# A hybrid decoder layer on eight cores: when work is issued around the attention units, and which buffers it uses

### What is the reference?

```python
a = rms_norm(x, mix_norm_g)
u, q, k, v = split(a @ w_in)                      # 512 channels each
# mixer A: 4 groups of 128 channels, windows 2/4/8/16
pooled = causal_mean(u, window) - u
A = (pooled @ pool_w[g]) * pool_scale
# mixer B: 8 heads of 64, q and k normalised over the head;
# for (window, dilation) in (128,1), (512,4), (2048,16):
#   p = exp(q k^T + bias) over the window; acc += p v; den += sum p
B = acc / den
h = x + concat(A, B) @ w_out
y = h + relu(rms_norm(h, mlp_norm_g) @ w_up)**2 @ w_down
```

### Which lines change?

- `vs`, in which v gathers ahead of its store, gets a second buffer for blocks 0 to 7, in space that later holds the operands of attention.
- Delays in `pend` are counted in pairs of units once attention runs: one `tick` for each pair, none for each group. The pooled groups get delays of their own.
- Blocks 7 to 11 are projected in `LAST_ORDER`, u last. The loads of the first pair of heads are issued inside block 7, only 6 groups run ahead of attention (16 before), and the other 58 are spread to unit 160.
- First weights and residual are loaded at unit 155 (before: behind the join at 166) into space of the projection weights and of `aT`; join and load of mixed channels are both at unit 186. The ring has 12 tiles instead of 14, and the tiles of the MLP lie in another order.
- Copies of weights: 5 in blocks 4 to 6, 10 between units 4 and 130, 3 at 206, 222 and 238.
- x is squared on ScalarE for all blocks (before: GpSimd for 8 to 11).

```diff
@@ -21,7 +21,7 @@
 NEG = -30000.0
 DILS = (1, 4, 16)
 POOLW = (2, 4, 8, 16)
-NW = 14
+NW = 12
 
 
 
@@ -138,6 +138,15 @@
         P.add("WF", what=what, kt=kt, n=P.bump("ws_" + what))
 
 
+POOL_GROUPS = (1, 2, 2, 3, 5, 4, 6, 4, 5, 6, 7, 8, 9, 11, 10, 12)
+POOL_PAIRS = (1, 1, 1, 2, 3, 2, 3, 2, 3, 3, 3, 3, 5, 6, 5, 6)
+
+
+def vs_buffer(b):
+
+    return b % 2 if b < 8 else 0
+
+
 def proj_group(P, pend, b, what, e):
 
     own = b >= 4
@@ -151,28 +160,33 @@
     elif what == "u":
         if own and e == 0:
             P.bump("u_carry")
+    if what == "v":
+        k["vs_free"] = P.total.get("vst%d" % vs_buffer(b), 0)
     P.add("G", **k)
     if what in ("q", "k"):
         pend.append([1, lambda: square_qk(P, k)])
-        pend.append([3, lambda: finish_qk(P, k)])
+        pend.append([2 if P.n.get("pairs") else 3, lambda: finish_qk(P, k)])
     elif what == "v" and e == 3:
-        P.bump("vst", 16)
+        vb = vs_buffer(b)
+        P.bump("vst%d" % vb, 16)
         uses = [(s["bank"], s["use"]) for s in P.steps if s["kind"] == "G" and s["b"] == b and s["what"] == "v"]
-        P.add("VS", b=b, uses=uses)
+        P.add("VS", b=b, vb=vb, uses=uses)
     elif what == "u" and e == 3 and own:
         uses = [(s["bank"], s["use"]) for s in P.steps if s["kind"] == "G" and s["b"] == b and s["what"] == "u"]
-        pend.append([1, lambda: window_a(P, b, 0, uses)])
-        pend.append([2, lambda: window_b(P, b, 0, 0)])
-        pend.append([2, lambda: window_b(P, b, 0, 1)])
+        late = POOL_PAIRS if P.n.get("pairs") else POOL_GROUPS
+        at = iter(late)
+        pend.append([next(at), lambda: window_a(P, b, 0, uses)])
+        pend.append([next(at), lambda: window_b(P, b, 0, 0)])
+        pend.append([next(at), lambda: window_b(P, b, 0, 1)])
         for g in range(2):
-            pend.append([3 + g, lambda g=g: pool_out(P, b, g)])
-            pend.append([4 + g, lambda g=g: pool_mix(P, b, g)])
-        pend.append([4, lambda: window_a(P, b, 1, uses)])
+            pend.append([next(at), lambda g=g: pool_out(P, b, g)])
+            pend.append([next(at), lambda g=g: pool_mix(P, b, g)])
+        pend.append([next(at), lambda: window_a(P, b, 1, uses)])
         for o in range(4):
-            pend.append([5 + o, lambda o=o: window_b(P, b, 1, o)])
+            pend.append([next(at), lambda o=o: window_b(P, b, 1, o)])
         for g in range(2, 4):
-            pend.append([7 + g, lambda g=g: pool_out(P, b, g)])
-            pend.append([8 + g, lambda g=g: pool_mix(P, b, g)])
+            pend.append([next(at), lambda g=g: pool_out(P, b, g)])
+            pend.append([next(at), lambda g=g: pool_mix(P, b, g)])
 
 
 def square_qk(P, k):
@@ -234,7 +248,7 @@
 
 def block_thunks(P, pend, b, sq_next):
 
-    order = LAST_ORDER if b >= 10 else OWN_ORDER if b >= 4 else (["u0", "u1", "u2", "u3"] if b == 3 else []) + (HALO_ORDER if b else FIRST_ORDER)
+    order = LAST_ORDER if b >= 7 else OWN_ORDER if b >= 4 else (["u0", "u1", "u2", "u3"] if b == 3 else []) + (HALO_ORDER if b else FIRST_ORDER)
     n = len(order)
     at = {}
 
@@ -260,7 +274,8 @@
         proj_group(P, pend, b, order[i][0], int(order[i][1]))
         for f in at.get(i, ()):
             f()
-        tick(pend)
+        if not P.n.get("pairs"):
+            tick(pend)
         if i == n - 1:
             P.n["mm_end%d" % b] = P.total["mm"]
     return [lambda i=i: thunk(i) for i in range(n)]
@@ -329,15 +344,15 @@
         k["stores"] = {n: P.total[n] for n in ("zst0", "zst1", "zst2", "zst3", "zst4")}
     elif kind == "VL2":
         P.bump("vl2", 32)
-        k["stores"] = {"vst": P.total["vst"]}
+        k["stores"] = {n: P.total[n] for n in ("vst0", "vst1")}
     else:
         P.bump("vl1_%d" % (k["g"] + 1), 32)
-        k["stores"] = {"vst": P.total["vst"]}
+        k["stores"] = {n: P.total[n] for n in ("vst0", "vst1")}
     P.add(kind, **k)
 
 
 PROJ_SEMS = ("x_ld0 x_ld1 x_ld2 x_sq_act x_sq_pool x_on x_rs x_dg x_rt mm u_carry u_pool u_edge u_mm ust0 ust1 w_a w_b "
-             "z_sq k_bones k_rs z_mul_q z_mul_k zst0 zst1 zst2 zst3 zst4 vst").split()
+             "z_sq k_bones k_rs z_mul_q z_mul_k zst0 zst1 zst2 zst3 zst4 vst0 vst1").split()
 
 
 def attention(P, pend, loads, fill, conv_at):
@@ -377,7 +391,7 @@
                         P.bump("y_mul")
                         P.bump("yst%d" % (y % 2), 16)
                         P.add("OY", pair=H // 2, j=j, c=c, g=g, y=y, on=on)
-                    pend.append([2, ex])
+                    pend.append([1, ex])
             for ld in [x for x in loads if x[0] <= i + 1 and (x[2]["c"] == 1 or P.n.get("kv_end"))]:
                 loads.remove(ld)
                 emit_load(P, ld[1], ld[2])
@@ -495,39 +509,43 @@
                 table_first(P)
     tab = [lambda pw=pw: table_load(P, pw) for pw in range(6)]
     tab += [lambda pw=pw, hg=hg: table_exp(P, pw, hg) for pw in range(6) for hg in range(2)]
+    loads = [ld for c in (1, 2) for j in range(4) for ld in pair_loads(P, c, j)]
     for b in range(4, 8):
-        for i, t in enumerate(block_thunks(P, pend, b, "act" if b < 7 else "pool")):
+        for i, t in enumerate(block_thunks(P, pend, b, "act")):
             t()
-            if tab and i % 3 == 1:
+            if tab and i % 2 == 1:
                 tab.pop(0)()
-            if i == 12 and b in (5, 7):
+            if (b, i) in ((4, 8), (5, 2), (5, 10), (6, 2), (6, 10)):
                 convert(P)
-    for t in tab:
-        t()
-    while pend:
-        tick(pend)
-    loads = [ld for c in (1, 2) for j in range(4) for ld in pair_loads(P, c, j)]
-    for ld in [x for x in loads if x[0] == 0]:
-        loads.remove(ld)
-        emit_load(P, ld[1], ld[2])
-    P.banks = [b for b in P.banks if b < 2]
+            if b == 7 and i == 14:
+                assert not tab
+                for ld in [x for x in loads if x[0] == 0]:
+                    loads.remove(ld)
+                    emit_load(P, ld[1], ld[2])
+
     def kv_end():
         P.n["kv_end"] = 1
 
+    def early():
+        P.add("EARLY", mm=P.total["mm"], x_on=P.total["x_on"])
+        first_weights(P)
+        load_resid(P, 0)
+
     def joined():
         P.join(PROJ_SEMS)
-        first_weights(P)
-        load_resid(P, 0)
-
-    proj = [t for b in range(8, 12) for t in block_thunks(P, pend, b, "pool")]
-    for t in proj[:16]:
+        load_mix(P, 0)
+
+    proj = [t for b in range(8, 12) for t in block_thunks(P, pend, b, "act")]
+    for t in proj[:6]:
         t()
+    P.banks = [b for b in P.banks if b < 2]
+    P.n["pairs"] = 1
     items = [lambda it=it: mlp_item(P, it) for it in ITEMS]
     cut = ITEMS.index(("u", 3, 20, 0))
-    fill = spread(proj[16:], 0, 152)
-    fill += [(150, kv_end), (166, joined), (186, lambda: load_mix(P, 0))] + spread(items[:cut], 190, 386)
+    fill = spread(proj[6:], 0, 160)
+    fill += [(154, kv_end), (155, early), (186, joined)] + spread(items[:cut], 190, 386)
     fill.sort(key=lambda x: x[0])
-    attention(P, pend, loads, fill, tuple(range(6, 134, 16)) + tuple(range(136, 216, 10)))
+    attention(P, pend, loads, fill, tuple(range(4, 144, 14)) + (206, 222, 238))
     P.banks += [2, 3]
     for t in items[cut:]:
         t()
@@ -616,7 +634,7 @@
     zs = [A.take(1024) for _ in range(5)]
     diag = A.take(2048, F32).rearrange("p (e t) -> p e t", e=4)
     identf = A.take(512, F32)
-    vs = A.take(6144).rearrange("p (j r d) -> p j r d", j=4, r=4)
+    vs = [A.take(6144).rearrange("p (j r d) -> p j r d", j=4, r=4)]
     ub = A.take(8448, F32).rearrange("p (g r c) -> p g r c", g=4, r=4)
     ubf = ub.rearrange("p g r c -> p g (r c)")
     l1 = A.take(4224, F32).rearrange("p (g r c) -> p g r c", g=2, r=4)
@@ -645,13 +663,16 @@
     fs = T.take(6144, F32)[0:8, :]
     rb = T.take(32, F32)[0:32, :]
     wst = [T.take(16384, F32).rearrange("p (k e) -> p k e", k=8) for _ in range(2)]
+    vs.append(T.take(6144).rearrange("p (j r d) -> p j r d", j=4, r=4))
+    T.at = mark + 26656
     hk = [T.take(4096, F32).rearrange("p (h q) -> p h q", h=8) for _ in range(6)]
 
     C = Carver()
+    cT = C.take(8192).rearrange("p (k t) -> p k t", k=8)
     wring = [C.take(2048).rearrange("p (k c) -> p k c", k=8) for _ in range(NW)]
-    cT = C.take(8192).rearrange("p (k t) -> p k t", k=8)
+    assert C.at == 32768
+    hT = [C.take(16384, F32).rearrange("p (m t) -> p m t", m=8) for _ in range(2)]
     ffT = C.take(32768).rearrange("p (f t) -> p f t", f=32)
-    hT = [C.take(16384, F32).rearrange("p (m t) -> p m t", m=8) for _ in range(2)]
     mixb = C.take(8192).rearrange("p (k t) -> p k t", k=8)
     rl = [C.take(2048, F32) for _ in range(2)]
     rstc = C.take(2048, F32)
@@ -998,15 +1019,16 @@
                 elif what == "v":
                     ew.wait_ge(S["x_rt"], b + 1)
                     ew.wait_ge(S["mm"], k["mm"] + 1)
-                    if b and ei == 0:
-                        ew.wait_ge(S["vst"], 16 * b)
-                    if ei == 0 and b == 0:
+                    vb = vs_buffer(b)
```

(20 more changed lines are left out.)

### What did one profiled run look like?

One profiled execution on the slowest core, in us unless ns is written; L12 is line 12 of the kernel. 1 busy time (PEld: TensorE's weight loads), 2 busy tenths in 40 slices (PEclk: granted clock), 3 DMA queues, 4 the chain that ended last, 5 costly groups with the idle time before them and its releaser, 6 DMA issues.

```text
span 1881.5 us, 32844 instructions; the slowest of 8 cores (1861.3 to 1881.5 us)
## 1 busy us (share of the span) xinstructions
PE 1648.3 (88%) x10806; PEld 865.3 (46%) x10806; DVE 776.5 (41%) x1241; ACT 690.0 (37%) x1157; POOL 219.2 (12%) x194
## 2 busy tenths in 40 slices
PE   4688897766777673999999999999999999999999
PEld 1233342444454461555555555555444444444444
DVE  2346665454564451543444445345233232232331
ACT  3345653435555451543244344334112122031120
POOL 2122364222221110001001001001000000000000
PEclk8889998878998986999999999999999999999999
DMA  8637438325362687867567466546666576666553
GB/s 175 165 80 172 109 94 212 88 48 163 66 174 63 141 161 213 231 172 218 151 199 232 139 217 194 147 151 181 189 215 179 165 220 186 181 200 188 175 159 109
DMA packets 171553, 306.67 MB, mean 163 GB/s; under 512 B 34928, under 2 KB 79088, under 8 KB 168512
## 3 DMA queue, kind: packets, MB, share of 16 engines
q1 hardware_dynamic: 164944, 272.61, 48.0%
q0 software_dynamic: 5280, 31.61, 10.7%
q10 hardware_dynamic: 1168, 0.36, 0.1%
HBM read 290.98 MB, written 64.01 MB: 189 GB/s over the span
## 4 chain that ended last, share of the span: by engine, by line
PE 76%; DMA 7%; DVE 6%; issue 4%; ACT 3%; POOL 2%; SPq 1%; DVEq 0%; ACTq 0%; POOLq 0%
PE ps L835 23%; PE ps L844 23%; PE ps L742 10%; PE ps L820 6%; PE ps L778 5%; DMA vsc<-arena 4%; PE ps L805 3%; DMA mixs<-arena 2%; DVE arena L1076 1%; DVE arena L1015 1%; PE ps L811 1%; PE ps L809 1%; POOL arena L1161 1%; DMA arena<-xT 1%; PE ps L715 1%
## 5 line engine op out<-in xcount | busy, mean ns | idle before, releaser
L844 PE MATMUL ps<-arena 128*128 128x512 bf16 x2048 | 457.9, 379 | 0.0
L835 PE MATMUL ps<-arena 128*128 128x512 bf16 x2048 | 452.0, 380 | 0.0
L742 PE MATMUL ps<-arena 128*128 128x512 bf16 (+1 forms) x1280 | 313.5, 396 | 10.6 <-DVE arena L994 3.9
L844 PEld LDWEIGHTS ps<-arena 128*128 128x128 bf16 x2048 | 199.7, 98 | 233.2
L835 PEld LDWEIGHTS ps<-arena 128*128 128x128 bf16 x2048 | 199.8, 98 | 231.7 <-issue 1.6
L1102 DVE TENSOR_TENSOR arena<-arena 128x512 bf16<-128x512 f32 x256 | 177.9, 695 | 257.7 <-ACT arena L949 257.5
L949 ACT ACTIVATE arena<-ps 128x512 f32<-128x512 f32 x256 | 152.9, 597 | 346.6 <-PE ps L835 345.8
L1076 DVE TENSOR_TENSOR arena<-arena 128x512 bf16<-128x512 bf16 x384 | 193.2, 519 | 198.1 <-ACT arena L918 171.9
L918 ACT ACTIVATE arena<-ps 128x512 bf16<-128x512 f32 x384 | 208.1, 594 | 154.1 <-PE ps L778 149.9
L742 PEld LDWEIGHTS ps<-arena 128*128 128x128 bf16 x1280 | 127.2, 103 | 164.0 <-issue 45.6
L778 PE MATMUL ps<-arena 128*128 128x128 bf16 x1536 | 160.0, 252 | 10.2 <-ACT arena L918 8.2
(11 more groups left out here) (68 smaller groups left out, 1035.1 us busy)
## 6 DMA issues: line engine op xcount, KB each, us to landing
arena<-wup_bf SPq DMA_DIRECT2D x256, 256.0 KB, 3.1
arena<-wdn_bf SPq DMA_DIRECT2D x256, 256.0 KB, 2.9
arena<-wo_bf SPq DMA_DIRECT2D x64, 256.0 KB, 3.2
arena<-xT SPq DMA_DIRECT2D x8, 2048.0 KB, 8.6
out<-arena SPq DMA_DIRECT2D x64, 256.0 KB, 2.1
arena<-vsc SPq DMA_DIRECT2D x72, 192.0 KB, 5.4
arena<-vsc SPq DMA_DIRECT2D x16, 768.0 KB, 6.9
arena<-xT POOLq DMA_DIRECT2D x22, 512.0 KB, 8.4
```

Of the source, the lines that this page charges most:

```text
L742: t = e.matmul(o, lhsT=lhsT, rhs=rhs, start=kt == 0, stop=kt == 7)
L835: t = e.matmul(bank(k["bank"]), lhsT=wring[k["wt"] % NW][:, j, :], rhs=cT[:, j, :], start=j == 0, stop=j == 7)
L844: t = e.matmul(bank(k["bank"]), lhsT=wring[k["wt"] % NW][:, j, :], rhs=ffT[:, 8 * q + j, :], start=q + j == 0, stop=q == 3 and j == 7)
```

### How fast was the old version?

| | |
|---|---|
| time, median of 3 | 1881.89 us (1877.51 to 1885.94) |
| profiled execution | 1883.01 us; span of its slowest core 1881.5 us, fastest 1861.3 us |
| TensorE matmul busy | 1648.3 us (88%) |
| VectorE / ScalarE / GpSimd busy | 776.5 / 690.0 / 219.2 us |
| DMA | 306.67 MB, mean 163 GB/s |

### Faster or slower?

New time over old: 0.9364, so faster.

The changed kernel takes 1761.38 us (median of 4, 1754.34 to 1775.49) where the kernel before takes 1883.91 us in the same comparison: a ratio of 0.9364, 95% interval 0.930 to 0.9427, or 120 us less. The profiled execution took 1775.49 us, the longest of the four; the span of its slowest core, core 1, is 1773.9 us. Some executions further down ran at a lower clock on one or both halves of the chip; every ratio, and every time given with the experiments, leaves those out.

A forecast was written before the change was run, and what follows sets the result against it. TensorE works without gaps at clock 1.00 behind 850 us, so only the time ahead can shrink. 60 + 12 + 30 + 8 - 8 = 102 us, from 1881.9 to about 1780; predicted 1782 us, between 1742 and 1832.

The forecast's parts named there:

- 60 us of waits: Attention with blocks 8 to 11: 60 of 82 us of TensorE waits for squares and pooled windows taken as removed.
- 12 us of clock: Attention with blocks 8 to 11: clock rising from 0.89 to about 0.94 shortens 242 us of work by some 12.
- the early weights and the moved copies together with 30 us: Ahead of the output projection: 30 of 38 us of load wait and issue stall counted as removed.
- its way to slower: Waits return for exponentials, moved copies hold up blocks 4 to 6, late copies stop the ring: about 1900 us, slower 0.04.
- 12 less 4 us: Blocks 4 to 7, idle 29.2 us: early loads and second buffer give 12, less 4 for a second fill with ones.
- the 8 us charged: ScalarE in attention: 16 added squares of x at 1.04 us each, 8 of the 17 us charged as cost.

### Why was the prediction right, and where its steps were not?

The forecast was 1782 us (1742 to 1832) and the time is 1761.38 us, 0.9364 of the kernel before. The direction, the stage and the main cause were right; three terms of the sum were not.

**The main cause.** The delays of the follow-up steps, counted in pairs of units. Before, the normalising matmul of a q or k group stood in TensorE's program in the same pair of units as the group's own matmuls, right behind them, so TensorE waited for the eviction and the square: 44.0 us in attention, and 37.8 us for the pooled windows. Put alone into the kernel before, the pairs took 55 us off (ratio 0.9708, 0.9689 to 0.9727); taken alone out of the changed kernel, they cost 41 us, with 85.5 us of these two waits back. The stage between first score and output projection moved by 46.3 and 48.3 us. The forecast had 60 us of waits and 12 us of clock for this, 72 in all: the mechanism was right, the size 17 to 31 us too large. Part of it is seen: the pooled chain still stopped TensorE for 16.2 us in the changed kernel, 24.4 with the pairs alone, one wait of 9.2 us for ScalarE's pooled output appeared, and the waits of the scores for exponentials rose from 8.2 to 15.6 us. The 12 us of clock came only in part from the pairs. The forecast had 0.94 for the stage; over the cores it was 0.87 to 0.90 before, 0.88 to 0.91 with the pairs alone, and 0.88 to 0.93 in the changed kernel.

**The 32 us without matmuls ahead of the output projection.** The forecast credited the early weights and the moved copies together with 30 us. Putting weights and residual late again changed nothing in the time (ratio 0.9355 against 0.9364). The copies are what costs: with them at their old places the stage from first score to output projection was 32.7 us longer, mostly in a stop of 40 us on the slowest core, in which a single issue on SyncE took 17.54 us while two copies of w_down ran. That stop lies in front of the wait for mixed channels and is another one. The wait for mixed channels itself took 31.4 to 39.0 us over the eight cores before and 5.7 to 8.1 after the change; it came back to 13.5 to 18.3 us with the copies at their old places and to 10.7 to 17.2 with the late weights, so both bear on it. The two together were not run, so how they share the gap of before stays open. In the kernel before, the chain through the gap (core 3) is a store of mixed channels that lands late and their load behind it:

```profile
716.96 14.88 DMA mixs<-arena
731.96 5.63 DMA arena<-mixs
```

But copies have to be somewhere. Five in blocks 4 to 6, where before there was one in block 5 and one in block 7, cost 15 to 22 us ahead of attention, as the run with the old places shows (a range, because three kernels with the same program up to the first unit start it at 280.2, 283.2 and 287.0 us); the net of moving them is 11 to 18 us in the stages, and 12 us in the ratios, whose intervals overlap. The forecast named this cost only in its way to slower, and put nothing for it in the sum.

The chain of waits of the changed kernel shows this cost (core 1, 140 to 192 us: start, us, what; L1226 stores q and k, L1049 normalises q on VectorE into one of the buffers that these stores free, L775 is the pooled mix). One issue on SyncE takes 10.84 us, and one store of k takes 25.12 us from issue to landing:

```profile
134.66 10.84 SPq L1226
...
159.33 25.12 DMA ksc<-arena
...
184.56 0.06 DVE arena L1049
...
186.76 0.59 PE ps L775
```

The stores of q and k around it, median us to landing, with the early copies (core 1, 125 to 190 us; the copy of w_out is among them) and, in the second fence, with the copies at their old places (core 1, 125 to 173 us):

```profile
wo_bf<-w_out POOLq DMA_DIRECT2D x2, 1024.0 KB, 16.4
...
qsc<-arena SPq DMA_DIRECT2D x6, 128.0 KB, 11.2
...
ksc<-arena SPq DMA_DIRECT2D x4, 128.0 KB, 20.9
```

```profile
qsc<-arena SPq DMA_DIRECT2D x7, 128.0 KB, 4.3
...
ksc<-arena SPq DMA_DIRECT2D x4, 128.0 KB, 9.5
```

**The second buffer of values.** The forecast looked for its gain in blocks 4 to 7, with the early loads, at 12 less 4 us. It is worth 20.1 us by the sum of squares of x for block 4, which is taken late in block 3: in blocks 1 to 3 VectorE waited three times for the store of values, 29.2 us in all, and its queue held up everything behind it. The trace of before shows that wait in VectorE's list; TensorE's list of these blocks (40 to 140 us) names only ScalarE. This term was missed and misplaced. With one buffer again the first unit starts 12 to 19 us later, and the kernel takes 18 us more by the ratios (0.9461 against 0.9364).

**The earlier start of attention** is worth nothing that can be measured: with the old start the ratio is 0.9388 against 0.9364. The early start gains 28 to 35 us ahead of the first unit and gives 32.0 back between the units.

**Squares of x on ScalarE.** They take 1.045 us each, as the forecast read (1.04). Whether the 8 us charged for them are right was not tried; nor were the order with u last, the new delays of the pooled steps in blocks 4 to 6 and the closer spacing of the table loads tried by themselves. Pairs (55 us alone, 41 when taken out), copies (11 to 18) and the second buffer (12 to 19) make 64 to 92 of the 120 us. The other 28 to 56 lie with the untried parts and with what the parts do together, and stay open. The stages put 13 to 27 of them ahead of the first unit (45.3 us gained there, plus 21.5 for the copies, less 17.3 for the ten groups, 12.4 for the buffer and 10.5 for the start, is 27; read from the two other kernels that run the same program up to there, it is 19 and 13).

So the main cause was read rightly, but that the sum of 102 us came within 18 of the measured 120 is in part luck: terms credited with too much (the pairs, and the copies without their price) and gains that were missed (the values in blocks 1 to 3, and the part that stays open) point opposite ways.

### What carries over to other kernels?

Where one program order serves all engines, count the distance of a dependent step in units of the work that fills the time, not in calls that come in bursts: the step should stand one full unit behind its producer. When a wait of the busiest engine names another engine, go on to what that one waited for, up to the DMA at its head. A large background copy that moves takes its cost along: price the place it goes to as well as the one it leaves.

### What did the runs show of the hardware?

- Issuing a 256 KB tile on SyncE, 0.3 to 0.9 us for those just ahead, took 17.54 us for one and 5.09 for the next while two cast copies of 1024 KB issued on GpSimd were in flight; the median tile landed in 29.1 us, and in 5.8 where no copy ran. A small store behind them in the same queue was late by as much, and with it the engine whose buffer it frees: TensorE stood still for 40 us.
- In the eight profiled executions, from 760 us on, all eight cores kept TensorE busy and it was granted 1.00 of its clock (2.4 GHz), except cores 0 and 1 of one of them. There the clock fell late, on core 1 with no gap ahead of it: 1.00 up to 1650 us, 0.89 over 1650 to 1700 us, 0.81 behind that, which cost 15 to 17 us.
